# Storing older rows first, another chunk order and a part of the operand split on GpSimd in a hybrid decoder's input projection

**Trace summary.** One profiled execution on the slowest core, in us unless ns is written; L12 is line 12 of the kernel. 1 busy time (PEld: TensorE's weight loads), 2 busy tenths in 40 slices (PEclk: granted clock), 3 DMA queues, 4 the chain that ended last, 5 costly groups with the idle time before them and its releaser, 6 DMA issues. The chain is left out here.

```text
span 3477.7 us, 60865 instructions
## 1 busy us (share of the span) xinstructions
PE 3062.9 (88%) x22405; PEld 2909.5 (84%) x22405; DVE 2649.5 (76%) x4694; ACT 1759.4 (51%) x3014; POOL 882.7 (25%) x1058
## 2 busy tenths in 40 slices
PE   5889899876728999999856997999999999999996
PEld 5889899876727888888754877999899999999996
DVE  5889878855737888888655668889986789867887
ACT  4555656543415555555302445564456655566552
POOL 1011112211216666666220001111221122211121
PEclk8899999998869999999867998999999999999998
DMA  8455556545472223222023646657897778877694
GB/s 295 157 194 193 170 175 210 150 131 105 115 284 77 96 92 104 94 97 85 29 80 127 202 153 205 236 209 250 210 271 237 241 244 237 247 236 239 218 262 144
DMA packets 313569, 617.31 MB, mean 178 GB/s; under 512 B 41778, under 2 KB 135288, under 8 KB 309180
## 3 DMA queue, kind: packets, MB, share of 16 engines
q1 hardware_dynamic: 263900, 492.21, 43.2%
q0 software_dynamic: 47520, 103.45, 11.3%
q10 hardware_dynamic: 1856, 17.77, 1.3%
HBM read 415.54 MB, written 197.77 MB: 176 GB/s over the span
## 5 line engine op out<-in xcount | busy, mean ns | idle before, releaser
L3178 PE MATMUL ff_ps<-ff_x_hi,ff_w_hi 128*128 128x352 f32 x2688 | 875.4, 326 | 30.7 <-DVE ff_x_lo L3311 28.4
L3180 PE MATMUL ff_ps<-ff_x_hi,ff_w_lo 128*128 128x352 f32 x2688 | 868.5, 323 | 0.0
L3179 PE MATMUL ff_ps<-ff_x_lo,ff_w_hi 128*128 128x352 f32 x2688 | 866.5, 322 | 0.0
L3220 ACT ACTIVATE ff_w_hi<-ff_wp 128x512 fp32r<-128x512 f32 x672 | 418.4, 628 | 472.2 <-PE ff_ps L3180 449.1
L3307 DVE TENSOR_TENSOR ff_w_lo<-ff_wp,ff_w_hi 128x512 fp32r<-128x512 f32 x672 | 460.2, 687 | 112.8 <-ACT ff_w_hi L3220 109.1
L3178 PEld LDWEIGHTS ff_ps<-ff_x_hi,ff_w_hi 128*128 128x128 f32 x2688 | 507.8, 189 | 35.7 <-issue 33.1
L600 PE MATMUL pin_ps<-pin_x_hi,pin_w_hi 128*128 128x352 f32 x1428 | 485.3, 340 | 55.2 <-DVE pin_x_lo L759 28.6
L3179 PEld LDWEIGHTS ff_ps<-ff_x_lo,ff_w_hi 128*128 128x128 f32 x2688 | 509.9, 190 | 0.0
L3180 PEld LDWEIGHTS ff_ps<-ff_x_hi,ff_w_lo 128*128 128x128 f32 x2688 | 508.6, 189 | 0.0
L602 PE MATMUL pin_ps<-pin_x_hi,pin_w_lo 128*128 128x352 f32 x1428 | 468.8, 328 | 0.0
L601 PE MATMUL pin_ps<-pin_x_lo,pin_w_hi 128*128 128x352 f32 x1428 | 468.6, 328 | 0.0
(11 more groups left out here) (567 smaller groups left out, 5704.9 us busy)
## 6 DMA issues: line engine op xcount, KB each, us to landing
ff_wp<-in_w_unit SPq DMA_DIRECT2D x320, 256.0 KB, 4.2
ff_wp<-tmp_w_sums SPq DMA_DIRECT2D x256, 256.0 KB, 4.5
in_wp<-in_w_in SPq DMA_DIRECT2D x170, 256.0 KB, 3.3
in_wp<-tmp_w_sums_in SPq DMA_DIRECT2D x136, 256.0 KB, 3.5
tmp_f<-ff_st POOLq DMA_DIRECT2D x192, 176.0 KB, 3.8
xp<-tmp_f SPq DMA_DIRECT2D x48, 704.0 KB, 9.0
tmp_yo<-ff_st POOLq DMA_DIRECT2D x176, 176.0 KB, 5.9
tmp_w_sums<-ff_wp SPq DMA_DIRECT2D x32, 768.0 KB, 5.8
```

Of the source, the lines that this page charges most:

```text
L3178: pe.matmul(dst, wh, xh, start=(k == 0), stop=False)
L3179: pe.matmul(dst, wh, xl, start=False, stop=False)
L3180: mm = pe.matmul(dst, wl, xh, start=False, stop=(k == KH - 1))
L3220: act.activation(w_hi[:, i], wp[:, n % 2, W_OF[i]], ACT.Copy).then_inc(whi_ready, 1)
```

**Timings so far.**

- time, median of 3: 3478.34 us
- the profiled execution's own time: 3479.52 us
- its span in the profile: 3477.7 us
- TensorE matmul busy: 3062.9 us (88%)
- VectorE busy: 2649.5 us (76%)
- ScalarE busy: 1759.4 us (51%)
- GpSimd busy: 882.7 us (25%)
- first matmul of the input projection starts at: 93.1 us
- its last one starts at: 947.2 us

**Reference program.**

```python
z = (h @ w_in + b_in).astype(F32)
mq, mk, mv, mo, mi, mf, gqkv, gg, gb, ga, hq, hf, hi, hg = split_cols(z)
...
xc = jnp.concatenate([buf0.astype(F32), gqkv], axis=1)
conv = jax.nn.silu(sum(cw[j] * xc[:, j:j + L] for j in range(CONV_W)))
buf1 = xc[:, L:]
gq, gk, gv = jnp.split(conv, 3, axis=-1)
gq = l2norm(heads(gq, G_HEADS)) * HEAD_DIM ** -0.5
gk = l2norm(heads(gk, G_HEADS))
```

**Change tried.**

`IN_PAIRS` gets another order: the gate chunk goes from the first place to the ninth, and a pair that is only stored comes last. GpSimd's stores are issued with the rows of older units ahead of those of newer ones. The conv columns of the last group are no longer stored from `z` one chunk after another by GpSimd: VectorE copies them to `carry` and `hist`, and two transfers of SyncE's queue write them near the end. At each token-group turn GpSimd makes three of the seven low parts of x (`BY_POOL`). Squares, head sums and the logarithms of the norms come one product later. At the start the first splits go ahead of the small constants.

```diff
@@ -401,8 +401,8 @@
                                    ).then_inc(scaled, 1)
 
 
-IN_PAIRS = [(0, 0), (22, 23), (1, 2), (3, 4), (24, 25), (5, 6), (7, 8), (26, 27), (9, 10), (11, 12), (28, 29), (14, 15),
-            (30, 13), (16, 17), (31, 32), (18, 19), (20, 21)]
+IN_PAIRS = [(22, 23), (1, 2), (3, 4), (24, 25), (5, 6), (7, 8), (26, 27), (9, 10), (0, 0), (28, 29), (14, 15), (30, 13),
+            (16, 17), (31, 32), (18, 19), (20, 21), (11, 12)]
 IN_UNITS = len(IN_PAIRS)
 CHUNK_RAW, CHUNK_GATED = range(*C_RAW), range(*C_OUTGATE)
 CHUNK_NORMED, CHUNK_VALUE, CHUNK_FORGET = range(*C_CONVN), range(*C_CONVV), range(*C_FORGET)
@@ -436,11 +436,20 @@
         row, ra_out, conv, silu, sig, square, done, kept, tmp, soft, rnormed = (
             [S(f"{n}{r}") for r in range(2)] for n in ("row", "ra_out", "conv", "silu", "sig", "square", "done", "kept",
                                                        "tmp", "soft", "rnormed"))
-        (whi_ready, wlo_ready, xhi_ready, xlo_ready, prod, sums, diffs, p1_ready, p16_ready, p167_ready, p165_ready,
-         c11_ready, c12_ready, c21_ready, c22_ready, norm, log, hist_in, cst, lb_exp, lb_left, lb_step, tap) = (
-            S(n) for n in ("whi", "wlo", "xhi", "xlo", "prod", "sums", "diffs", "p1", "p16", "p167", "p165", "c11", "c12",
-                           "c21", "c22", "norm", "log", "hist_in", "cst", "lb_exp", "lb_left", "lb_step", "tap"))
+        (whi_ready, wlo_ready, xhi_ready, xlo_ready, xlo_pool, prod, sums, diffs, p1_ready, p16_ready, p167_ready, p165_ready,
+         c11_ready, c12_ready, c21_ready, c22_ready, norm, log, hist_in, conv_out, cst, lb_exp, lb_left, lb_step, tap) = (
+            S(n) for n in ("whi", "wlo", "xhi", "xlo", "xlo_pool", "prod", "sums", "diffs", "p1", "p16", "p167", "p165", "c11", "c12",
+                           "c21", "c22", "norm", "log", "hist_in", "conv_out", "cst", "lb_exp", "lb_left", "lb_step", "tap"))
         CSTS = 6
+        BY_POOL = (1, 3, 5)
+
+        def xlo_done(eng, b, i):
+
+            first = PRODUCTS + (b - 1) * (PRODUCTS - len(BY_POOL)) if b else 0
+            if b and i in BY_POOL:
+                eng.wait_ge(xlo_pool, (b - 1) * len(BY_POOL) + BY_POOL.index(i) + 1)
+            else:
+                eng.wait_ge(xlo_ready, first + i + 1 - (sum(j < i for j in BY_POOL) if b else 0))
 
         group = lambda n: n // IN_UNITS
         rank = lambda n: n % IN_UNITS
@@ -455,7 +464,7 @@
         s_stored = lambda n: 32 * sum(1 for m in range(n % 2, n + 1, 2) if is_fresh(m))
         cell = lambda a, i: a[:, i].rearrange("p (k c) -> p k c", k=KH)
 
-        chunk_of = lambda n, r: None if not 0 <= n < UNITS or (rank(n) == 0 and r) else IN_PAIRS[rank(n)][r]
+        chunk_of = lambda n, r: None if not 0 <= n < UNITS or (r and IN_PAIRS[rank(n)] == (C_GATE, C_GATE)) else IN_PAIRS[rank(n)][r]
         is_in = lambda n, r, chunks: chunk_of(n, r) is not None and chunk_of(n, r) in chunks
         before = lambda n, r, chunks: sum(1 for m in range(n) if is_in(m, r, chunks))
         user = lambda n, r: before(n, r, USERS)
@@ -467,8 +476,6 @@
 
             if is_in(n, r, [C_GATE]):
                 return 16
-            if is_in(n, r, CHUNK_CONV):
-                return 32 if group(n) == TGROUPS - 1 else 0
             return 32 if is_in(n, r, CHUNK_RAW) or is_in(n, r, CHUNK_FORGET) else 0
 
         left_z = lambda n, r: sum(leaves_z(m, r) for m in range(n % 2, n + 1, 2))
@@ -509,7 +516,9 @@
                 sp.dma_start(d["w_sums_in"][r, :, 1:4], wp[:, u, WS1:WS4 + 1]).then_inc(s_out[u], 16)
 
             def load_x(b, j):
-                sp.wait_ge(xlo_ready, PRODUCTS * b)
+                xlo_done(sp, b - 1, PRODUCTS - 1)
+                if b > 1:
+                    xlo_done(sp, b - 1, BY_POOL[-1])
                 load_quarter(sp, xp, d["xT"], b, j).then_inc(x_in[j], 16)
 
             sp.dma_start(hist[:], d["hist"].rearrange("j p b k -> p j b k")).then_inc(hist_in, 16)
@@ -521,6 +530,11 @@
                         load_w(n + 2, i)
                     if n and loads_block(n - 1) and i in (1, 3, 5, 6):
                         load_x(group(n - 1) + 1, (1, 3, 5, 6).index(i))
+            for r in range(2):
+                sp.wait_ge(conv[r], before(UNITS, r, CHUNK_CONV))
+            sp.dma_start(d["p_conv"].rearrange("j p k -> p j k"), carry[:]).then_inc(conv_out, 16)
+            sp.dma_start(d["s_conv"].rearrange("j p b k -> p j b k"), hist[:]).then_inc(conv_out, 16)
+            sp.wait_ge(conv_out, 32)
             for u in range(2):
                 sp.wait_ge(s_out[u], s_stored(UNITS - 2 + (UNITS + u) % 2))
 
@@ -544,6 +558,24 @@
 
             for m in range(1, UNITS + 5):
                 for r in range(2):
+                    n = m - 4
+                    if is_in(n, r, CHUNK_NORMED):
+                        pool.wait_ge(done[r], user(n, r) + 1)
+                        store(n, r, chunk_of(n, r) - 1, ra[:, r], ra_out[r])
+                for r in range(2):
+                    n = m - 2
+                    if is_in(n, r, CHUNK_VALUE) or is_in(n, r, CHUNK_GATED):
+                        pool.wait_ge(done[r], user(n, r) + 1)
+                        store(n, r, chunk_of(n, r) - 1, ra[:, r], ra_out[r])
+                    elif is_in(n, r, CHUNK_FORGET):
+                        pool.wait_ge(kept[r], before(n, r, CHUNK_FORGET) + 1)
+                        store(n, r, R_HG0 + 2 * r + 1, ra[:, r], ra_out[r])
+                for r in range(2):
+                    n = m - 2
+                    if is_in(n, r, CHUNK_FORGET):
+                        pool.wait_ge(done[r], user(n, r) + 1)
+                        store(n, r, R_HG0 + 2 * r, zr(n, r), z_out[n % 2][r])
+                for r in range(2):
                     n = m - 1
                     if is_in(n, r, [C_GATE]):
                         pool.wait_ge(row[r], n + 1)
@@ -552,25 +584,12 @@
                     elif is_in(n, r, CHUNK_RAW):
                         pool.wait_ge(row[r], n + 1)
                         store(n, r, chunk_of(n, r) - 1, zr(n, r), z_out[n % 2][r])
-                    elif is_in(n, r, CHUNK_CONV) and group(n) == TGROUPS - 1:
-                        j = chunk_of(n, r) - C_CONVN[0]
-                        pool.wait_ge(row[r], n + 1)
-                        pool.dma_start(d["p_conv"][j], z[:, n % 2, r, L(n):L(n) + Z0]).then_inc(z_out[n % 2][r], 16)
-                        pool.dma_start(d["s_conv"][j], seqs(zr(n, r)[:, L(n):GRP_T])[:, :, NT - Z0:NT]).then_inc(z_out[n % 2][r], 16)
-                    n = m - 2
-                    if is_in(n, r, CHUNK_VALUE) or is_in(n, r, CHUNK_GATED):
-                        pool.wait_ge(done[r], user(n, r) + 1)
-                        store(n, r, chunk_of(n, r) - 1, ra[:, r], ra_out[r])
-                    elif is_in(n, r, CHUNK_FORGET):
-                        pool.wait_ge(kept[r], before(n, r, CHUNK_FORGET) + 1)
-                        store(n, r, R_HG0 + 2 * r + 1, ra[:, r], ra_out[r])
-                    if is_in(n, r, CHUNK_FORGET):
-                        pool.wait_ge(done[r], user(n, r) + 1)
-                        store(n, r, R_HG0 + 2 * r, zr(n, r), z_out[n % 2][r])
-                    n = m - 4
-                    if is_in(n, r, CHUNK_NORMED):
-                        pool.wait_ge(done[r], user(n, r) + 1)
-                        store(n, r, chunk_of(n, r) - 1, ra[:, r], ra_out[r])
+                if ends_block(m):
+                    b = group(m) + 1
+                    for i in BY_POOL:
+                        pool.wait_ge(xhi_ready, PRODUCTS * b + i + 1)
+                        pool.tensor_tensor(x_lo[:, i], xp[:, X_OF[i]], x_hi[:, i].bitcast(F32), ALU.subtract
+                                           ).then_inc(xlo_pool, 1)
             for r in range(2):
                 pool.wait_ge(ra_out[r], 32 * user(UNITS, r))
                 for u in range(2):
@@ -592,7 +611,7 @@
                         pe.wait_ge(read, n)
                     pe.wait_ge(wlo_ready, PRODUCTS * n + i + 1)
                     if opens_block(n):
-                        pe.wait_ge(xlo_ready, PRODUCTS * group(n) + i + 1)
+                        xlo_done(pe, group(n), i)
                     dst = ps[:, i, 0:HALF_T]
                     for k in range(KH):
                         wh, wl = cell(w_hi, i)[:, k], cell(w_lo, i)[:, k]
@@ -601,9 +620,9 @@
                         pe.matmul(dst, wh, xl, start=False, stop=False)
                         mm = pe.matmul(dst, wl, xh, start=False, stop=(k == KH - 1))
                     mm.then_inc(prod, 1)
-                    if is_in(n - 2, 0, CHUNK_NORMED) and i in (1, 3, 5):
-                        head_sums(n - 2, *((0, 0), (0, 1), (1, 0))[i // 2])
-                    if is_in(n - 3, 0, CHUNK_NORMED) and i == 0:
+                    if is_in(n - 2, 0, CHUNK_NORMED) and i in (2, 4, 6):
+                        head_sums(n - 2, *((0, 0), (0, 1), (1, 0))[i // 2 - 1])
+                    if is_in(n - 3, 0, CHUNK_NORMED) and i == 1:
```

(33 more changed lines are left out.)

**Outcome.** New time over old: 0.9862, so faster.

The changed kernel takes 3430.56 us (median of 4 runs, 3427.94 to 3432.49) against 3477.74 us before (median of 4 as well, one run more than in the table of the kernel before): ratio 0.9862, 95% interval 0.9845 to 0.9879, 47 us faster. The profiled execution spans 3427.7 us against 3477.7 us.

The account below looks back on a forecast made before the run. TensorE was taken to set the input projection's pace, lengthened by its stops. Savings of 42 (stores), 13 (squares), 7 (low parts) and 8 us (clock) sum to 70 us, hence 3408 us, range 3380 to 3438.

Parts of the forecast that it names:

- An old store stands behind a new row: Last token group: GpSimd waits for a newer row before issuing the older ra store; new store order removes 42 us.
- The size of that term: 42 us: Stores in the last token group: 16 + 16 us from two 18 us square waits, plus a 10.1 us hold.
- Squares and sums one product later, about half, 13 us: Input projection: the other seven square waits sum to 27.6 us; later squares and sums, and lighter units, save about 13 us.
- Three of seven low parts on GpSimd, 7 us: Token-group turns: low parts of x hold TensorE 14.8 us; three on GpSimd, 3.6 us each, fit inside a unit, saving perhaps 7.
- Fewer stops give back some clock, 8 us: Input projection: matmuls right after a TensorE stop run slow, so fewer stops give back about 8 us.
- The start stays: Start of the projection: its 13.8 us stays, since splits only swap places with the constants on VectorE.
- The way to a slower end: VectorE makes squares late, so stops only move; GpSimd subtractions queue behind stores, holding two turns 11 us each: 3500 us; slower 0.03.

**Why the prediction was right, and which of its steps were not.**

The forecast was 3408 us, 70 us faster, with a range of 3380 to 3438; 3430.56 us lies inside it, near its upper end. The way and the place were right. Of four terms two came true, the stores, a little larger than said, and the clock; the other two brought nothing. For the largest, the mechanism that was given is the smaller half of what the runs showed.

**The main cause.** Before, in the last token group, GpSimd issued the small conv-row transfers (the last three columns in front of each convolution, an output of their own) ahead of the older store of the tile `ra` that the next convolution was waiting for. Transfers of 12 KB in 12-byte runs took 13.0 us to land, and the 320 KB store behind them 11.9 us in place of 3.6. VectorE waited 54.4 us for such stores, in four waits, and with it the squares, the head sums and TensorE. Taking only the conv rows off GpSimd took the kernel from 3492.28 to 3433.87 us (ratio 0.9827), and the store landed in 3.7 us. Only putting the older stores ahead of them gave 3428.45 us (0.9820). All the rest of the change without these two gave 0.9994 (0.9979 to 1.0008). So the two store parts remove the same wait, either is enough, and their gains do not add.

**"An old store stands behind a new row"** was the mechanism given for the stops of 18, 18 and 10 us: GpSimd waits for a newer row before it issues an older store. It is the smaller half. With the conv rows off GpSimd but its wait for the newer row kept in the old place, the last group took 246.7 us; without the wait 234.2; before 288.9. So the wait in the order costs 12.5 us and the slow transfers in the queue 42.2 us. By the whole times the two are 7.6 and 50.9 us. The step that failed is that a store was taken to land soon once it was issued. The prediction's rows gave VectorE's wait for a landing, 14.2 us, but not when that store was issued; the trace had it, at 719.65 us, as VectorE began to wait at 719.5 us. The Trainium skill, "DMA: Bandwidth & Descriptors", section "Two DMAs through the same engine are not ordered", says that within one queue of one DMA engine descriptors start in order; this case agrees, with 3.7 us for the store with nothing of the kind ahead of it and 11.9 us with the conv rows ahead. Order within a queue can't be all of it: with the older stores put first, SyncE's weight loads, on another queue, took 10.9 us beside the conv rows, against 3.3 us with the conv rows gone. Whether the store was held by its place in the queue or by DMA engines busy with the small pieces, no run shows.

**The size of that term: 42 us.** The last group became 57.0 us shorter (288.9 to 231.9 us). About 48 us of that are stops, TensorE's waits falling from 63.4 to 15.8 us; nearly all the rest is the clock, below. The three stops that the sum counted gave 14.5 + 14.4 + 10.1 = 39.0 us (18.21 to 3.68, 18.10 to 3.67, 10.11 to nothing). A fourth, of 10.25 us at 908.9 us, was left out (the waits that the prediction read end at 860 us), and it too was gone once the conv rows were off GpSimd.

**"Squares and sums one product later, about half, 13 us": nothing.** In the first two groups the six waits of the head sums for the square were 23.7 us before and 25.1 us after. Without the later places, with only the conv rows moved, all nine were 36.1 us; with the whole change 37.3. By the diff the square moves as far as the sum that waits for it, so in the order of the program the distance between them did not change. That this is the reason was not tried by itself.

**"Three of seven low parts on GpSimd, 7 us": a small loss.** The waits for the low parts of x at the turns fell from 14.8 us to 16.8 - 10.6 - 2.4 = 3.8 us (less the start), but with the split taken out of the whole change they are 21.1 - 10.6 - 2.4 = 8.1 us, so the split is worth 4.3 us of that. It cost more elsewhere: with it TensorE's waits for the low parts of w, for the squares and for VectorE's additions were 11.0 us longer over the projection. The size of a GpSimd subtraction was right (3.6 us estimated, median 3.59 measured). What failed is that it was taken to run beside VectorE: at the first turn three VectorE operations took 3.32, 4.62 and 2.63 us in place of 0.69, 1.62 and 0.69, which is 7.6 us more for 3 x 1.62 = 4.9 us taken off. With the split taken out again the two turns were 2.9 and 2.5 us shorter; the total times of the runs can't tell a difference of that size, and the loss is hardly beyond what such a stretch varies from trace to trace.

**"Fewer stops give back some clock, 8 us": about right.** For the same 4356 matmuls and head sums of the projection TensorE was busy 743.5 us before and 736.5 us after, 7.0 us less. The granted clock of the last group rose from 0.89 to 0.97, and from the first to the last matmul of the projection from 0.93 to 0.96. It goes with the stops: with only the conv rows off GpSimd the last group had 0.96 and the projection 735.7 us, with all of the change but the store parts 0.90 and 750.0 us.

**"The start stays": roughly.** The first matmul starts 2.7 us earlier, but the constants now lie behind the splits on VectorE; ScalarE waits 4.0 us for them ahead of its first copy of a product, and unit 1 comes 3.9 us later.

**The way to a slower end** had two halves: VectorE itself makes the squares late, and GpSimd's subtractions queue behind stores and hold each turn by 11 us. The first is false for the last group, where VectorE sat idle waiting for a landing; in the first two groups, where the squares' waits stayed, it wasn't tried. There ScalarE's sigmoid, which the square follows, waits for VectorE's convolution, 40.9 us in 13 waits before and 52.0 us in 14 after, so it may hold there. Of the second the loss is right in kind, at under 3 us a turn, but not its cause: at the first turn the subtractions stood idle for 0.57 to 1.11 us each, waiting for ScalarE's high part and for no store, and the turn was held by VectorE's stretched operations.

**What to carry to other kernels.**

Look at the time to landing of each transfer beside its size, by stretch: here 12 KB took 13 us, and the 320 KB store right behind them 11.9 us in place of 3.6. So put what somebody waits for ahead of such pieces, or collect them on chip and write them once, late and off that queue; with only that done the same conv columns of all nine chunks, 108 KB, landed in 8.2 us from SyncE's queue. Which of the two made the conv rows slow, the 12-byte runs or GpSimd's queue, was not tried apart. Before work is moved to GpSimd, see whether VectorE's operations keep their length beside it. Two parts of a change that remove the same wait are worth one of them. A consumer moved by the same step as its producer waited as long as before here. Stops of TensorE cost more than their length, since the granted clock is lower for some us behind them.

**What the runs showed of the hardware that was not expected.**

While GpSimd subtracted two tiles of on-chip memory, VectorE operations that also read two such tiles and began meanwhile did not finish until GpSimd had: 0.69 us became 3.32 and 2.63 us, 1.62 became 4.62, each ending 0.5 to 1.5 us after the end of a subtraction. It goes the other way as well. Five of the six subtractions began while such a VectorE operation was running, and they took 3.46 to 4.01 us; less the time up to the end of that operation (0.42 to 0.89 us) that is 3.04 to 3.12 us, and the sixth took 3.20 us. So the one that began first kept its length and the other waited. Two additions of VectorE with one operand in the matmul accumulators, at 386.76 and 387.38 us, took their usual 0.51 and 0.52 us in the middle of a subtraction that ran from 386.08 to 389.89 us. The Trainium skill, "VectorE: DVE Perf Modes", section "Two Vector instructions with no wait between them", names a second read interface of the on-chip memory that VectorE, for an operation with two inputs there, shares with GpSimd; the rows agree with that in kind, and the lengths of the waits are theirs alone.

The slow landing follows the small transfer wherever it stands: with the older stores ahead the 12 KB still took 13.0 us, `ra` 4.0 us, and the stores of `z` behind them 5.1 us. SyncE's weight loads beside them took 10.9 us in place of 3.3.
